# Five reorderings in a fused eight-stage network: constant loads, output rows, mixer row tiles, and the seats of odd heads

**Profile.** The page is one execution under the profiler, slowest core; times in us unless marked ns, Lnnn a source line. Parts: engine busy times, 40 slices in busy tenths (PEclk is TensorE's granted clock), DMA queues, the critical chain, the costliest instruction groups (busy, mean ns, idle before and its releaser), DMA issues.

```text
span 1447.3 us, 27976 instructions
## 1 busy us (share of the span) xinstructions
PE 1381.8 (95%) x10850; PEld 1192.1 (82%) x10850; DVE 947.4 (65%) x1447; ACT 792.5 (55%) x1308; POOL 9.4 (1%) x23
## 2 busy tenths in 40 slices
PE   7998899999999999999899999999999999899998
PEld 6986787878888889877788887888879987788886
DVE  4977727877665677656756657666567856765655
ACT  5455647766555566324655556555565633655554
POOL 1000000000000000000000000000000000000000
PEclk9999999999999999979999999999999999999999
DMA  9631453245555554202555555656545401465551
GB/s 340 230 128 59 149 203 143 75 159 202 175 190 197 179 175 151 83 4 78 198 191 177 195 193 172 206 175 194 196 147 191 145 17 57 150 208 184 181 196 57
DMA packets 62788, 229.81 MB, mean 159 GB/s; under 512 B 7008, under 2 KB 7264, under 8 KB 62448
## 3 DMA queue, kind: packets, MB, share of 16 engines
q1 hardware_dynamic: 60912, 220.23, 45.2%
q0 software_dynamic: 1792, 8.37, 1.6%
HBM read 227.53 MB, written 1.05 MB: 158 GB/s over the span
## 4 chain that ended last, share of the span: by engine, by line
PE 83%; DVE 9%; ACT 4%; issue 2%; DMA 2%; DVEq 0%; SPq 0%; ACTq 0%
PE PS L1098 22%; PE PS L777 19%; PE PS L1112 16%; PE PS L1100 11%; DVE w_lo L1972 2%; PE PS L766 1%; DMA weight_ring<-in_stream 1%; DVE out_operands L1994 1%; PE PS L1308 1%; PE PS L756 1%; PE PS L1302 1%; DVE arena L1938 1%; ACT arena L1460 1%; PE PS L1317 1%; DVE arena L2076 1%
## 5 line engine op out<-in xcount | busy, mean ns | idle before, releaser
L1098 PE MATMUL PS<-hT_both,w_hi 128*128 128x512 f32 x1376 | 489.2, 398 | 0.0
L1100 PE MATMUL PS<-hT_both,w_lo 128*128 128x256 f32 x1376 | 386.2, 281 | 0.0
L1098 PEld LDWEIGHTS PS<-hT_both,w_hi 128*128 128x128 f32 x1376 | 258.6, 188 | 63.1
L1100 PEld LDWEIGHTS PS<-hT_both,w_lo 128*128 128x128 f32 x1376 | 259.9, 189 | 3.1
L777 PE MATMUL PS<-hT_both,w_hi 128*128 128x256 f32 x1392 | 255.5, 286 | 2.3 <-DVE w_lo L1972 1.2
L777 PEld LDWEIGHTS PS<-hT_both,w_hi 128*128 128x128 f32 x1392 | 217.8, 192 | 6.5 <-issue 5.2
L2254 DVE TENSOR_TENSOR w_lo<-weight_ring,w_hi 128x1024 fp32r<-128x1024 f32 x176 | 207.2, 1218 | 1.1 <-ACT w_hi L1711 1.1
L777 PE MATMUL PS<-hT_both,w_lo 128*128 128x256 f32 x696 | 197.1, 283 | 0.0
L2260 DVE TENSOR_TENSOR w_lo<-weight_ring,w_hi 128x1024 fp32r<-128x1024 f32 x88 | 107.8, 1225 | 125.5 <-ACT w_hi L1720 125.5
L1711 ACT ACTIVATE w_hi<-weight_ring 128x1024 fp32r<-128x1024 f32 x176 | 175.5, 1046 | 1.3 <-DMA weight_ring<-in_stream 1.3
L1972 DVE TENSOR_TENSOR w_lo<-weight_ring,w_hi 128x1024 fp32r<-128x1024 f32 x107 | 126.0, 1219 | 53.7 <-ACT w_hi L1489 53.7
(11 more groups left out here) (296 smaller groups left out, 1800.7 us busy)
## 6 DMA issues: line engine op xcount, KB each, us to landing
weight_ring<-in_stream SPq DMA_DIRECT2D x411, 512.0 KB, 4.4
norm_gain<-in_gains_in POOLq DMA_DIRECT2D x8, 512.0 KB, 4.0
consts<-in_csts POOLq DMA_DIRECT2D x1, 1864.0 KB, 12.0
arena<-in_taps_in SPq DMA_DIRECT2D x4, 384.0 KB, 3.6
arena<-in_bias_in POOLq DMA_DIRECT2D x1, 1152.0 KB, 12.1
x_res<-in_x_in SPq DMA_DIRECT2D x2, 512.0 KB, 3.8
lora<-in_lora_in POOLq DMA_DIRECT2D x2, 512.0 KB, 3.6
x_out<-yT SPq DMA_DIRECT2D x2, 512.0 KB, 2.7
```

The source lines that it names most:

```text
L1098: pe.matmul(PS[:, b, :], Wh[:, u, k, :], HT2[:, k], start=(k == 0), stop=(k == KT - 1), skip_group_check=True)
L1100: ins = pe.matmul(PS[:, b, 0:T], Wl[:, u, k, :], Hh[:, k, :], start=False, stop=(k == KT - 1), skip_group_check=True)
```

**Starting point.**

| what | value |
|---|---|
| timed runs, median | 1438.73 us (1438.38 to 1441.32, 3 runs) |
| the profiled execution's own time | 1449.09 us |
| its span | 1447.3 us |
| mean granted TensorE clock | 0.985 |
| TensorE matmul busy | 1381.8 us, 95% |
| VectorE busy | 947.4 us, 65% |
| ScalarE busy | 792.5 us, 55% |

**Task.**

```python
def second_block(x, ...):
    for l in range(DEPTH):
        x = x + 0.5 * swiglu(rms_norm(x, ffn1_norm[l]), ...)
        proj = rms_norm(x, mix_norm[l]) @ w_in[l]
        y_rwkv = rwkv7_group(proj[..., :RWKV_IN], ...)
        y_ret = retnet_group(proj[..., RWKV_IN:])
        x = x + jnp.concatenate([y_rwkv, y_ret], axis=-1) @ w_out[l]
        x = x + 0.5 * swiglu(rms_norm(x, ffn2_norm[l]), ...)
    return rms_norm(x, final_norm)

def rwkv7_group(...):           # 8 heads of 64, state 64x64 per head
    ...
    # state = state*w + (state a) b^T + v k^T ; y = state r      (256 steps)
    y = rwkv7_scan(r_h, heads(decay), k_h, v_h, -kk, kk * a_h)
    # group norm per head over 64, then gains, bonus and gate
```

**Patch.** Constants: the load of the late constants waits for the fifth job of the first stage. Rows: the last three output rows are split ahead of the next stage's first tiles in all attention and mixer stages. Mixer: the tiles of output rows 0 to 4 stand between its last small matrices and the sums of the group norm, the accumulators use other banks, and some row and output splits of ScalarE and VectorE stand inside the inversion. Seats: a head of odd parity keeps its chunks in swapped halves, so that its operands' and outputs' halves are `q ^ e`; three of the four token transposes become four 64 x 64 matmuls with an identity each. The local term and the state's term of the output are summed in PSUM. The FFN's last two steps also lose a split by parts.

```diff
+        def seat(q, e):
+            return half(q ^ e)
+        def acc_bank(kind, part):
+            return (2, 3, 6, 7)[part] if kind == "mix" else part
...
             pool.wait_ge(sem(f"w_loaded{NSLOT - 1}"), 16)
+            pool.wait_ge(sem("job_made"), 5)
             pool.dma_start(CSTt[:, CST_HEAD:], csts[:, CST_HEAD:]).then_inc(sem("const_loaded"), 16)
             pool.dma_start(DIST.rearrange("p a b c -> p (a b c)"), bias_in).then_inc(sem("const_loaded"), 16)
...
                 step(FT - 2)
-                step(FT - 1, None, (0, 1, 2))
+                step(FT - 1)
                 pe.wait_ge(sem("dn_lo"), f0 + FT)
                 pe.wait_ge(sem("act_lo"), f0 + FT)
-                down(FT - 1, False, True, (0, 1))
-                down(FT - 2, False, False, (3,))
-                down(FT - 1, False, True, (2, 3))
+                down(FT - 1, False, True)
...
                         for j in range(4):
-                            ins = pe.transpose(PS[:, b + c2, j * P:(j + 1) * P],
-                                               src[:, j, c2 * P:(c2 + 1) * P], ident)
+                            if i == 0:
+                                ins = pe.transpose(...)
+                                continue
+                            o = (4 * c2 + j) * HD
+                            for q in range(2):
+                                tokens = slice(c2 * P + q * CH, c2 * P + (q + 1) * CH)
+                                for e in range(2):
+                                    ins = pe.matmul(PS[seat(q, e), b + e, o:o + HD], src[half(e), j, tokens],
+                                                       ident[half(e), half(e)], start=True, stop=True)
...
-                    for h in range(NH):
-                        for q in range(2):
-                            ins = pe.matmul(PS[half(q), 2 * g + h // 4, (h % 4) * P:(h % 4 + 1) * P],
-                                            XI[half(q), g, place_of(h // 2, h % 2), :],
-                                            AW[half(q), g, h].rearrange("p a b -> p (a b)"), start=True, stop=True)
+                    for j in range(4):
+                        for e in range(2):
+                            for q in range(2):
+                                ins = pe.matmul(PS[seat(q, e), 4 * g + e, j * P:(j + 1) * P],
+                                                XI[half(q), g, place_of(j, e), :],
+                                                AW[half(q), g, 2 * j + e].rearrange("p a b -> p (a b)"),
+                                                start=True, stop=True)
...
                 transitions()
-                own([(2, 4, False)])
                 reads(0)
+                pe.wait_ge(sem("state_made"), 3 * l + 1)
+                own([(2, 6, False)])
                 pe.wait_ge(sem("m_summed"), 2 * l + 1)
-                pe.wait_ge(sem("state_made"), 3 * l + 1)
                 carried(1, 7)
                 reads(1)
+                row(0, (0,))
...
-                carried(2, 4)
+                carried(2, 6)
                 local(0)
                 local(1)
+                row(1, (0,))
...
                 ins.then_inc(sem("ys_made"), 1)
+                row(0, (1,))
...                # first sums of the group norm
+                row(1, (1,))
+                row(2, (0,))
...                # second sums of the group norm
+                row(2, (1,))
+                row(3)
+                row(4)
+                last_rows("mix", tile0, n)
...
 # ScalarE, in the mixer
                 for s in range(INV_STEPS):
                     for g in range(2):
                         ...
+                    if s in (1, 2):
+                        row_hi(ph, s - 1)
+                    elif s > 2:
+                        act.wait_ge(sem("y_ret_made"), 2 * l + s - 2)
+                        y_hi(ph, s - 3)
...
 # ScalarE, after a stage (VectorE likewise with row_lo)
-                    row_hi(n, 5)
+                    for i in range(5, 8):
+                        row_hi(n, i)
                     ahead(n + 1)
-                    row_hi(n, 6)
-                    row_hi(n, 7)
...
 # VectorE, in the inversion
                         if g == 1 and s < 4:
                             retention(s)
+                        elif g == 1:
+                            y_lo(ph, 0)
...
                     if s < 4:
                         factors_made = output_factors(s)
+                    else:
+                        row_lo(ph, 0)
```

More of the change, by code:

```diff
@@ L883, in attention, with out_row @@
                         ins.then_inc(sem("pt_made"), 1)
-            def out_projection(kind, tile0, n, y_wait):
[L887 to L904, removed]
+            def out_row(kind, tile0, n, i, ts=range(NTT)):
+                outs, groups = outs_before(n)
+                k = WOUT[kind][1][i]
+                g = [a <= k < b for a, b in Y_GROUPS[kind]].index(True)
+                pe.wait_ge(sem("y_lo"), groups + g + 1)
+                pe.wait_ge(sem("row_lo"), 8 * outs + i + 1)
+                for t in ts:
+                    y = [a[:, k, t * P:(t + 1) * P] for a in (YH, YL)]
+                    for half in range(2):
+                        w = [row_of(kind, part, i)[:, half * 512:(half + 1) * 512] for part in range(2)]
+                        ins = three_passes(PS[:, acc_bank(kind, 2 * t + half), :], y, w, i == 0, i == 7)
+                        if i == 7:
+                            ins.then_inc(sem("acc_made"), 1)
+                if i < 4 and ts[-1] == NTT - 1:
+                    ins.then_inc(sem("row_used"), 1)
@@ L906, in even_layer, with last_rows @@
+            def last_rows(kind, tile0, n):
+                for t in range(NTT):
+                    for i in range(5, 8):
+                        out_row(kind, tile0, n, i, (t,))
+            def out_projection(kind, tile0, n, y_wait):
+                for i in range(5):
+                    y_wait(WOUT[kind][1][i])
+                    out_row(kind, tile0, n, i)
+                last_rows(kind, tile0, n)
             def even_layer(tile0, jb0, hn0, n):
@@ L1102, in gate_up, with down @@
                         ins.then_inc(sem(("gate_made", "gu_made")[part]), 1)
-                def down(i, start, stop, parts=range(4)):
+                def down(i, start, stop):
                     s = i % SS
                     w = [a[:, 3 * s + 2].rearrange("p a b -> p (a b)") for a in (Wh, Wl)]
-                    for part in parts:
+                    for part in range(4):
                         t, half = divmod(part, 2)
@@ L1115, in down, with step @@
                             ins.then_inc(sem("acc_made"), 1)
-                    if not stop and parts[-1] == 3:
+                    if not stop:
                         ins.then_inc(sem("down_made"), 1)
-                def step(i, it=None, parts=range(4)):
+                def step(i, it=None):
                     if i:
@@ L1129, in step @@
                     pe.wait_ge(sem("act_lo"), turns(it, FLOOP, f0 + i))
-                    down(i - 1, i == 1, False, parts)
+                    down(i - 1, i == 1, False)
                 for i in range(SS):
@@ L1269, in mixer @@
                                     rows = slice(e * HD, (e + 1) * HD)
-                                    ins = pe.matmul(PS[half(q), b + e, o:o + CH], lhs[rows, j, tokens],
+                                    place = half(q) if i < 2 else seat(q, e)
+                                    ins = pe.matmul(PS[place, b + e, o:o + CH], lhs[rows, j, tokens],
                                                     rhs[rows, j, tokens], start=True, stop=True)
@@ L1285, in mixer @@
                         for e in range(2):
-                            h = 2 * j + e
+                            h, o = 2 * j + e, (4 * g + j) * HD
                             for q in range(2):
[L1288 to L1291, removed]
+                                ins = pe.matmul(PS[half(q), 2 + e, o:o + HD],
+                                                LakT[seat(q, e), g, place_of(j, e), :],
+                                                Vtok[seat(q, e), g, h * HD:(h + 1) * HD], start=True, stop=True)
+                    if g == 1:
+                        ins.then_inc(sem("w1_made"), 1)
                 pe.wait_ge(sem("l_masked"), 10 * l + 10)
@@ L1339, in own @@
                                     h = slice((2 * j + e) * HD, (2 * j + e + 1) * HD)
-                                    lhs = (Btok, Ktok)[part][half(q), g, h]
-                                    rhs = (AU[g][half(q), 1, h], Vtok[half(q), g, h])[part]
+                                    at_ = seat(q, e)
+                                    lhs = (Btok, Ktok)[part][at_, g, h]
+                                    rhs = (AU[g][at_, 1, h], Vtok[at_, g, h])[part]
                                     ins = pe.matmul(PS[half(e), b, j * HD:(j + 1) * HD], lhs, rhs,
@@ L1361, in transitions @@
```

(77 more changed lines are left out.)

39 lines of the change are left out of this document (19 added, 20 removed).

**Outcome.** About level: a run takes 0.34% less time than it did.

The change made the kernel slightly faster: 1438.53 us median of 20 timed runs, where the kernel before has 1442.9 us over its 20 runs in the same comparison. The ratio is 0.9966 with a 95% interval of 0.9953 to 0.9978, a gain of about 4.9 us where 11 were forecast. One timed run of 1529.84 us at a granted clock of 0.845 is left out of the ratio.

A forecast was written before the change was run, and what follows sets the result against it. TensorE was taken to bound the kernel; gains of 3.5 us at the start, 1.3 in the even layer and 7.6 for two mixers summed to 12.4, rounded down to 11, giving 1428 us, range 1420 to 1436.

The forecast's parts named there:

- 3.5 us at the start, as the constants share the DMA with the weight tiles: Kernel start: constants moved behind the fifth job let weight tiles land earlier, removing most of TensorE's stall, 3.5 us.
- 1.3 us for rows ahead of tiles in the even layer: Even layer: splitting output rows ahead of the next tiles removes TensorE's short wait for rows' low parts, 1.3 us.
- Of the mixer's 3.8 us of waits, 1 stays as gain: Mixer's end: row tiles fill TensorE's gaps, but part of the waiting returns later; of 3.8 us, 1 kept per mixer.
- this return of the waits: Mixer, behind the second sums: only three half-rows precede row 4, so part of the waiting returns at rows 4 and 5.
- The inverse's product takes 2.0 us in place of 3.54: Mixer: product alternating between two quadrants, 58 ns per matmul, takes about 2.0 us over four in place of 3.54.
- 1.3 us more from the chunk products and the token transposes: Mixer: chunk products and token transposes gain 1.3 us, giving 2.8 us per mixer together with the inverse's product.
- The strongest way to the other side: Both mixers' inversions fall to the lower clock, about 7 us each, giving 1442 us; slower overall had chance 0.05.

**Why the prediction was wrong.**

The direction was right, the size was not: 1428 us with a range of 1420 to 1436 was forecast, and 1438.53 measured. As a gain it is 4.9 us for 11. Part of the miss in the time itself is the base: the forecast counted from 1438.73 us, a median of 3 runs, and the kernel before has 1442.9 us over 20. Even from that base the gain is less than half of the forecast. The main cause is that the mixer's row tiles stand ahead of a part that only VectorE and ScalarE set. 18 more row matmuls per mixer than before (4.1 us at the 0.229 us that one of them takes in the traces) run ahead of the group norm's second sums. Behind these sums the last row's low part is ready 12.6 us later, and the last row matmul starts about 19.1 us later, with 66 row matmuls left as with 84. With the 18 put back behind the sums, and nothing else undone, the kernel took 1432.64 us where the whole change beside it took 1438.75.

- **"3.5 us at the start, as the constants share the DMA with the weight tiles": the sharing is there, the gain is shown only in part.** In the two traces the head norms' sums begin 5.2 us earlier (72.32 us for 77.48), with 3.4 us of idle time and a low-clock stretch of 3.4 us less. From 20 to 30 us the queue of the weight tiles moved 0.96 MB before and 3.05 MB after. But with the constants' wait taken away again it moved 1.48 MB, the sums began at 72.78 us and the stall did not return; the kernel had 1440.2 us and a ratio of 0.9988 (0.9973 to 1.0002), 1.7 us above the whole change by the medians. ScalarE then waited 5.8 us for tiles in place of 1.4, and it was hidden. A stall seen in one execution was booked in full as if every execution had it. What share of it the timed runs before had is not shown, nor whether VectorE's moved waits for the first gains help. On the DMA the Trainium skill, page "Trainium Kernel Development and Optimization", section "Key Constraints", says that transfers from different engines' queues run on the same 16 DMA engines and interleave. The trace agrees: from 20 to 25 us before, the constants' queue filled 79% of the engines' time and the tiles' queue 16%.
- **"1.3 us for rows ahead of tiles in the even layer": right.** From the end of the head norms' sums to the next stage's first matmul of the projections the even layer takes 81.8 us after and 83.2 before, 1.4 us less, and the wait for the rows' low part that went is 1.4 us.
- **"Of the mixer's 3.8 us of waits, 1 stays as gain": this step failed in its attribution and its size.** The waits that it names are 2.2 and 1.2 us, 3.4 in all. The order of the splits alone, with the mixer's functions as before, took the stretch behind the second sums from 21.99 to 19.95 us, of which 1.1 and 1.5 us are left at the next stage's projections. The row tiles between the matrices were then added to it. They lengthened the way to the sums and opened waits of 2.0 us for the rows' low parts and 1.4 us for the outputs' behind them, more than was granted. The prediction named this return of the waits, but priced it against idle time and not against the 4.1 us of work that it puts on the way to the sums. The tiles cost 6.1 us in the kernel's time, 3 us per mixer, where 1 us per mixer was to be gained.
- **"The inverse's product takes 2.0 us in place of 3.54": right to the rounding,** 1.98 us over four quadrants for two. Its records start 31 ns apart over four quadrants in rotation and 55 over two. The Trainium skill, page "TensorE: Matmul & The Clock Gate", section "Part 3: Packing small matmuls — row/col tiling", says that matmuls in different tiles of the array run concurrently; by that rule, the trace agrees.
- **"1.3 us more from the chunk products and the token transposes": this step failed.** The transposes became dearer: the 32 small matmuls of one of them (64 records in the trace, two for each) take 1.09 us, the 8 whole transposes that they replace 0.87 us, and the stretch rose from 9.25 to 10.03 us. The chunk products are set by VectorE's masks of 0.70 us each. Their stretch, 10.77 us, is also 10.84 us with the whole mixer put back as it was, so the seats have no part in it.
- **Not in the sum: pauses between dense small matmuls that no semaphore explains.** Behind the inverse's product TensorE stood still in this way for 1.5 and 0.5 us in the two mixers before, and for 2.8 and 2.6 us after; with the row matmuls put back behind the sums for 4.3 and 3.5 us. With the seats undone it was 1.0 and 1.8 us, the product slower, and the ratio 0.9978 (0.9964 to 0.9991): the 1.5 us per mixer gained at the product did not reach the end. The traces point to instructions that arrive too late. In the mixers of all eight traces 33 such pauses are longer than 0.5 us, and each ends 1.25 to 1.6 us after a packet of 16 KB of the instruction queue has landed. Neighbouring ones are 255 to 257 instructions of TensorE apart, or twice or three times that, and in the kernels with seats the first one behind the product falls on nearly the same instruction of the mixer in every trace. In a row they come 3.4 to 4.1 us apart, so 128 matmul records with their weight loads took 27 to 32 ns each there, pause included. No run changed the instruction supply alone. The Trainium skill, page "Runtime: NRT & Kernel Launch", section "Instruction fetch mechanics", says that instructions arrive in blocks of 16 KiB, and that crossing one is mostly hidden. The packets' size agrees; in this dense stretch the crossing is not hidden, with pauses of up to 1.75 us, and the measurement decides.
- **The strongest way to the other side** was a clock drop in both inversions. It did not come, and the record speaks for the opposite: it is the old mixer that drops. The inversion of the first mixer ran at the lower level for 17.1 us before, and for 20.5 us with the mixer put back. In both it began 1.6 to 1.7 us behind a pause of 1.5 us in the inversion. In the twelve changed mixers of the other six traces the longest pause there is 0.84 us, and no such stretch follows. The timed runs agree: of 56 of the two kernels with the old mixer 14 had a mean clock of 0.987 or less, of 73 with the changed mixer (the run of 1529.84 us aside) none. So the spans of the two profiled executions differ by 9.3 us where the ratio gives 4.9, and part of the 4.9 is this drop. Why it spares the changed mixer is open, and that the change is the cause rests on these counts alone.

The open remainder is the seats' own value without the row tiles. With the row matmuls put back behind the sums, seats kept, the timed runs at a clock of 0.991 or more took 1431.7 to 1433.7 us, and with the whole mixer put back 1431.1 to 1433.8, on another chip. So at equal clock the rest of the mixer's changes, taken together, bring nothing that can be measured. In the traces at full clock its mixer is even longer, 172.4 and 173.1 us for 169.6, with 4.3 and 3.5 us of unexplained pauses behind the product for 0.8. What it does bring is that the slow inversion stays away: its six runs all had a clock of 0.990 or more, where with the old mixer put back four of eight had 0.984 to 0.987 and took 1435.5 to 1441.8 us.

**What to carry to other kernels.**

Work that fills gaps on the busiest engine is only free if what follows is bound by that engine too: ask how long the other engines' chain behind the next join is, and leave at least as much work there as that chain lasts. Here 84 matmuls of 0.229 us filled a chain of 19.1 us, and 66 left 3.4 us idle. The order of splits on the helping engines (the rows needed now before the tiles needed later) gave 1.1 and 1.5 us per mixer with nothing moved on TensorE, and should be tried before anything moves on the busy engine. Small matmuls should rotate over all four quadrants, but count the matmuls that this adds, and look for pauses without a semaphore right behind them. Where those come 256 instructions apart, expect no gain from faster matmuls: here 1.5 us per mixer went into such pauses and into the dearer transposes. Last, count a forecast from as many runs of the kernel before as it will be compared with: here 3 runs lay 4.2 us below the median of 20.

**What the runs showed of the hardware.**

- The spacing of one-quadrant matmuls follows the number of quadrants that a sequence visits: with outputs of 64 x 128, the records start 55 ns apart over two quadrants (3.52 us for 64) and 31 ns over four (1.98 us for 64).
- The trace records two matmuls for each 64 x 64 matmul of these tiles, and one for each whole transpose. Four quadrant matmuls against an identity therefore cost 8 records of 17 ns, 136 ns for a block of 128 x 128, where the whole transpose has 109 ns.
- Dense runs of small matmuls pause for up to 1.75 us. Pauses that follow each other lie 127 or 128 matmul records apart, or a multiple of that, and each of the 33 pauses over 0.5 us ends 1.25 to 1.6 us behind the landing of a 16 KB instruction packet. The place is nearly the same from one execution to the next, the length is not: the same kernel had 7.0 and 4.5 us of such pauses in its two mixers together.
- Waits of TensorE of 1.4 and 2.0 us behind the second sums were followed by a low-clock stretch of 3.4 us in five of the ten mixers that have them; the work then took 20.7 us in place of 19.1. The six mixers with all 84 row matmuls left there have no such stretch.
- A pause of 1.5 us inside the inversion was followed by 17.1 and 20.5 us at the lower clock level in the two traces that have it, and the inversion took 27 us in place of 19 to 22.
